# Sample attention in a decoder step: bias summed as a 65th element, probabilities scaled by ScalarE

**Profile.** How to read it: one execution, slowest core, us unless ns; L and a number is a source line. 1 busy time by engine, 2 the same in 40 slices (tenths; PEclk the granted TensorE clock), 3 DMA queues, 4 the chain that set the end, 5 groups by cost and what they waited for, 6 DMA issues and landing times.

```text
span 1877.2 us, 33035 instructions
## 1 busy us (share of the span) xinstructions
PE 1790.7 (95%) x14516; PEld 1694.0 (90%) x14516; DVE 1002.3 (53%) x1060; ACT 875.7 (47%) x1016; POOL 774.7 (41%) x227
## 2 busy tenths in 40 slices
PE   8999989999979999999999978999999999899997
PEld 7888879999969999888989868999998888799997
DVE  4344454775386753545555555776343444367743
ACT  4455545443454444444444445443454555444443
POOL 4554545555215554321122101355364554545541
PEclk9999999999989999999999989999999999999999
DMA  8777854555434556746545532454667777535552
GB/s 273 245 239 268 292 196 159 183 177 165 132 106 160 179 175 208 217 154 167 165 141 165 150 86 90 147 179 159 211 207 278 239 253 270 192 133 179 179 180 84
DMA packets 306037, 346.36 MB, mean 185 GB/s; under 512 B 7847, under 2 KB 269479, under 8 KB 305887
## 3 DMA queue, kind: packets, MB, share of 16 engines
q1 hardware_dynamic: 257968, 260.36, 43.4%
q10 hardware_dynamic: 47927, 83.90, 12.6%
HBM read 299.66 MB, written 44.82 MB: 184 GB/s over the span
## 4 chain that ended last, share of the span: by engine, by line
PE 85%; DVE 8%; ACT 3%; issue 2%; DMA 1%; ACTq 1%; DVEq 0%; PEldq 0%
PE acc L1471 22%; PE acc L1472 21%; PE acc L1478 21%; PE mix L1613 2%; PE mix L1878 2%; PE mix L1533 1%; PE acc L1499 1%; PE acc L1500 1%; DVE w_lo L924 1%; PE mix L1602 1%; PE acc L1505 1%; PE mix L1631 1%; PE mix L1851 1%; DMA st<-in_state_ret_dram 1%; ACT w_hi L434 1%
## 5 line engine op out<-in xcount | busy, mean ns | idle before, releaser
L1377 POOL TENSOR_TENSOR w_lo<-raw,w_hi 128x2048 fp32r<-128x2048 f32 (+2 forms) x162 | 690.5, 4268 | 677.2 <-ACT w_hi L434 677.2
L1471 PE MATMUL acc<-g_hi,w_hi 128*128 128x264 f32 x2544 | 639.8, 290 | 8.6 <-DVE gate L1161 2.9
L1472 PE MATMUL acc<-g_lo,w_hi 128*128 128x264 f32 x2544 | 628.6, 284 | 0.0
L434 ACT ACTIVATE w_hi<-raw 128x2048 fp32r<-128x2048 f32 (+3 forms) x260 | 455.8, 1755 | 165.3 <-PE acc L1478 80.5
L924 DVE TENSOR_TENSOR w_lo<-raw,w_hi 128x2048 fp32r<-128x2048 f32 (+2 forms) x98 | 381.2, 3890 | 265.9 <-ACT w_hi L434 265.9
L1471 PEld LDWEIGHTS acc<-g_hi,w_hi 128*128 128x128 f32 x2544 | 479.2, 188 | 21.2 <-issue 16.4
L1472 PEld LDWEIGHTS acc<-g_lo,w_hi 128*128 128x128 f32 x2544 | 481.8, 189 | 1.3
L1478 PE MATMUL acc<-g_hi,w_lo 128*128 128x264 f32 x2544 | 342.3, 285 | 0.6 <-POOL w_lo L1377 0.6
L1478 PEld LDWEIGHTS acc<-g_hi,w_lo 128*128 128x128 f32 x2544 | 325.2, 188 | 3.2 <-issue 1.3
L1411 POOL TENSOR_TENSOR h_lo<-hid,h_hi 128x528 fp32r<-128x528 f32 x44 | 59.2, 1345 | 332.7 <-ACT h_hi L706 332.7
L1471 PE MATMUL acc<-h_hi,w_hi 128*128 128x264 f32 x664 | 164.1, 284 | 0.0
(11 more groups left out here) (244 smaller groups left out, 2290.8 us busy)
## 6 DMA issues: line engine op xcount, KB each, us to landing
raw<-in_w_ffn_in_dram SPq DMA_DIRECT2D x88, 1024.0 KB, 5.2
raw<-in_w_in_ret_dram SPq DMA_DIRECT2D x48, 1024.0 KB, 6.7
raw<-in_w_in_attn_dram SPq DMA_DIRECT2D x36, 1024.0 KB, 5.4
st<-in_state_ret_dram ACTq DMA_DIRECT2D x64, 512.0 KB, 6.5
out_dram<-st ACTq DMA_DIRECT2D x64, 512.0 KB, 6.8
raw<-in_w_ffn_out_dram SPq DMA_DIRECT2D x32, 768.0 KB, 4.3
raw<-in_w_ffn_out_dram SPq DMA_DIRECT2D x32, 640.0 KB, 4.4
raw<-in_w_out_ret_dram SPq DMA_DIRECT2D x16, 1024.0 KB, 8.7
```

The costliest lines, as they stand in the source:

```text
L434: A(w_hi[:, u % SPL, 0:size[u]], raw[:, u % RAW, 0:size[u]], ACT.Copy).then_inc(hi_split, 1)
L1377: TT(w_lo[:, u % SPL, 0:size[u]], raw[:, u % RAW, 0:size[u]], w_hi[:, u % SPL, 0:size[u]].bitcast(F32), ALU.subtract).then_inc(lo_by_pool, 1)
L1471: MM(out, wh, x_hi[:, ks[k], :], start=first and k == 0, stop=False)
L1472: MM(out, wh, x_lo[:, ks[k], :], start=False, stop=False)
```

**Old kernel.**

- time, median of 3: 1881.92 us (1880.67 to 1886.67)
- profiled execution: time, span: 1879.04 us, 1877.2 us
- busy: TensorE, VectorE, ScalarE, GpSimd: 95%, 53%, 47%, 41% of the span
- chain that ended last: TensorE 85%, VectorE 8%, ScalarE 3%
- bias added to the samples' scores (L1265, 128x64), 4 times: 0.22 to 3.17 us
- probabilities scaled by VectorE (L1282, 32x256), 4 times: 0.34, 0.34 and 4.10 us (minimum, median, maximum)
- granted TensorE clock, 965 to 975 us: 0.66 (1.00 in the ten us before)

**Computes.**

```python
def dilated_gather_decode(q, kv_new, kv_cache, dil, n_keys, slopes):
    ...
    s = (jnp.einsum('bthe,btkhe->bthk', q, kvg[:, :, :, 0]) * (ATT_DH ** -0.5)
         - slopes[:, None] * (dil * kk).astype(jnp.float32)[None, :])
    s = jnp.where((idx >= 0)[None, :, None, :], s, NEG_INF)
    m = jnp.max(s, axis=-1)
    p = jnp.exp(s - m[..., None])
    l = jnp.sum(p, axis=-1)
    o = jnp.einsum('bthk,btkhe->bthe', p, kvg[:, :, :, 1]) / l[..., None]
    return o, m, l

def attn_mixer(xn, kv_caches, w_in, w_out):
    ...
    for gi, (w, d) in enumerate(ATT_GROUPS):
        ...
    m_all = jnp.stack(ms)
    wts = jnp.stack(ls) * jnp.exp(m_all - jnp.max(m_all, axis=0))
    o = jnp.einsum('gblh,gblhe->blhe', wts, jnp.stack(outs)) / jnp.sum(wts, axis=0)[..., None]
    return o.reshape(B, L, D_MODEL).astype(xn.dtype) @ w_out, new_kv
```

**Change tried.** The products of a sample's query and keys are laid down with a stride of 65, and the bias is copied into the 65th place of each group by ScalarE once a quad, in step 1, behind `hi` and the copy of `qsel`; VectorE's sum then takes 65 elements, and the addition of the bias at the end of step 4 is gone. The first sum of a quad waits for the copy (`d_biased`). VectorE's scaling of the probabilities at the end of step 5 becomes a scaled copy on ScalarE in step 6, for which VectorE leaves the reciprocal (`d_inverse`). In steps n < 36 that copy stands at the head of step 6, ahead of `hi`; in the last quad (n = 42) it stands where `decode` is called, behind `exps`.

```diff
--- before.py
+++ after.py
@@ -298,6 +298,7 @@
         av = sq[:, 0:2, :]
         akrow = sq[:, 4:6, 0:UC]
         dprod = sq[:, 2:4, 0:UC]
+        dsum = sq[:, 2:4, 0:4 * 65].rearrange("p x (h e) -> p x h e", h=4)
         dP, dst = sq[0:32, 6, 0:UC], sq[0:32, 7, 2 * P:2 * P + 4]
         dS = sq[:, 7, 0:64].rearrange("p (x b h) -> p x b h", x=2, b=DECB)
         dPT = sq[:, 7, 64:128].rearrange("p (x n) -> p x n", x=2)
@@ -368,7 +369,7 @@
             sem("sc_done"), sem("sc_biased"), sem("max_ready"), sem("p_exp"), sem("rl_ready"), sem("p_ready"))
         pt_done, pt_ready, pv_done, pv_read = sem("pt_done"), sem("pt_ready"), sem("pv_done"), sem("pv_read")
         qr_turned, qs_hi, qs_ready, qsel_ready = sem("qr_turned"), sem("qs_hi"), sem("qs_ready"), sem("qsel_ready")
-        q_staged = sem("q_staged")
+        q_staged, d_biased, d_inverse = sem("q_staged"), sem("d_biased"), sem("d_inverse")
         qb_done, qb_read, ds_ready, ds_turned, dmax_ready, dp_exp, dp_ready, dpt_done, dpt_ready, dpv_done, \
             dpv_read = (sem("qb_done"), sem("qb_read"), sem("ds_ready"), sem("ds_turned"), sem("dmax_ready"),
                         sem("dp_exp"), sem("dp_ready"), sem("dpt_done"), sem("dpt_ready"), sem("dpv_done"),
@@ -804,6 +805,13 @@
                         at = 9 * P + 2 * AH + 16 * s
                         A(qsel[:].rearrange("p b (j r) -> p (b j) r", j=8),
                           tatt[:, at:at + 16].unsqueeze(2).broadcast_to([P, 16, 16]), ACT.Copy).then_inc(qsel_ready, 1)
+                    if s == 1:
+                        if quad:
+                            act.wait_ge(dpv_done, 2 * quad)
+                        A(dsum[:, :, :, 64], dbias[:, :, 4 * quad:4 * quad + 4], ACT.Copy).then_inc(d_biased, 1)
+                    if s == 6:
+                        act.wait_ge(d_inverse, quad + 1)
+                        A(dP, dP, ACT.Copy, scale=dst[:, 2:3]).then_inc(dp_ready, 1)
                     if s == 5:
                         act.wait_ge(dmax_ready, quad + 1)
                         A(dP, mix[0:32, 2, 0:2 * P], ACT.Exp, bias=dst[:, 0:1], accum_out=dst[:, 1:2])\
@@ -826,9 +834,11 @@
 
                 for n in range(36):
                     quad, s = n // 9, n % 9
+                    if quad and s == 6:
+                        decode(quad - 1, s)
                     if n:
                         hi(u0 + n + 2)
-                    if quad:
+                    if quad and s != 6:
                         decode(quad - 1, s)
                     if round_at(n - 1) is not None:
                         scaled(round_at(n - 1))
@@ -1255,15 +1265,17 @@
                     if 1 <= s <= 4:
                         for b in [2 * s - 2 + part for part in parts]:
                             dve.wait_ge(qb_done, 8 * q + b + 1)
-                            TT(dprod, kc[:, b], mix[:, 2 + b % 2, :].rearrange("p (x n) -> p x n", x=2), ALU.mult)\
+                            TT(dsum[:, :, :, 0:64], kc[:, b].rearrange("p x (h e) -> p x h e", h=4),
+                               mix[:, 2 + b % 2, :].rearrange("p (x h e) -> p x h e", x=2, h=4), ALU.mult)\
                                 .then_inc(qb_read, 1)
+                            if b == 0:
+                                dve.wait_ge(d_biased, q + 1)
                             dve.wait_ge(qb_read, 8 * q + b + 1)
-                            link(nc.vector.tensor_reduce(dS[:, :, b, :],
-                                                         dprod.rearrange("p x (h e) -> p x h e", h=4),
-                                                         AX.X, ALU.add))
-                    if s == 4 and 1 in parts:
-                        TT(dS, dS, dbias[:, :, 4 * q:4 * q + 4].unsqueeze(2).broadcast_to([P, 2, DECB, 4]),
-                           ALU.add).then_inc(ds_ready, 1)
+                            ins = nc.vector.tensor_reduce(dS[:, :, b, :], dsum, AX.X, ALU.add)
+                            if b < DECB - 1:
+                                link(ins)
+                            else:
+                                ins.then_inc(ds_ready, 1)
                     if s == 5 and 0 in parts:
                         dve.wait_ge(ds_turned, q + 1)
                         nc.vector.tensor_reduce(dst[:, 0:1], mix[0:32, 2, 0:2 * P], AX.X, ALU.max, negate=True)\
@@ -1278,8 +1290,7 @@
                 def decode_end(q, s):
                     if s == 5:
                         dve.wait_ge(dp_exp, q + 1)
-                        link(nc.vector.reciprocal(dst[:, 2:3], dst[:, 1:2]))
-                        TS(dP, dP, dst[:, 2:3], None, ALU.mult).then_inc(dp_ready, 1)
+                        nc.vector.reciprocal(dst[:, 2:3], dst[:, 1:2]).then_inc(d_inverse, 1)
                     if s == 7:
                         dve.wait_ge(dpv_done, 2 * q + 1)
                         nc.vector.tensor_copy(dprod, mix[:, 2, :].rearrange("p (x n) -> p x n", x=2))\
```

**Effect.** The kernel needs nearly the same time, 0.45% more.

The changed kernel takes 1890.15 us (median of 5, 1887.25 to 1892.54) against 1881.92 us: the ratio is 1.0045, with a 95% interval of 1.0034 to 1.0057, so about 8 us slower. The profiled execution of the changed kernel has a span of 1885.4 us, 8.2 us more than before. Both profiled executions (1879.04 and 1887.25 us) were faster than the medians, so what the traces add up to holds for these two executions.

What follows compares the result with a forecast made beforehand. TensorE, 95% busy, was taken to bound the attention layer. A gain of about 8 us against 11 us of waits and 5 of clock made it about 8 us slower: 1890 us, range 1883 to 1897.

Steps and rivals of the forecast that it cites:

- the clock term: Attention layer, behind the new waits: clock may drop, another 2 us each in two quads, some in the last; 5 us in all.
- The gain: Attention layer, steps 4 and 5: without bias addition and VectorE's scaling, waits and lowered clock come back, about 8 us.
- The wait for the bias copy: Step 1, first sum behind `hi` and `qsel`: 2.1 us lost in two quads, perhaps 1.4 between, 0.6 in the last.
- The wait for the scaled copy in the last quad: Last quad, copy behind `exps`: turn of the probabilities moves from 1127.59 to about 1131.1, 3.4 us.
- The sum: Whole kernel: 11 us of waits and 5 of clock against the gain, net about 8 us slower.
- The other side: New waits leave the clock up, half absorbed by following steps' slack: gain 8 against 6, 1880 us; no chance of its own.

**Why the prediction was right in its sum, and where a step was off.**

The main cause: two copies of 0.20 and 0.49 us were put behind long operations in ScalarE's in-order list, and TensorE, which bounds the kernel, waited for what hung on them. With both moved ahead of those operations and nothing else changed, the kernel took 1874.90 us instead of 1890.15 us, which is under the 1881.92 us of the kernel before. The forecast was 1890 us, for a net loss of 8 us: 16 us lost by waits and clock, 8 us won by taking the two operations off VectorE. The mechanism was right, the clock term was too large, and the total was met partly by luck.

- *The gain, forecast at about 8 us.* Right in its sum, with parts that missed in opposite directions. In the kernel before, the 128x64 bias addition on VectorE took 0.22 us in two quads (a quad is four heads) and 3.17 us in two others, and the 32x256 scaling 0.34 us three times and 4.10 us once. At the three long ones the layer got shorter by 1.88, 4.70 and 1.90 us, 8.5 us together. Of this 6.8 us came at the waits themselves, where the forecast had 5.2, and 1.72 us in the step behind the scaling, where TensorE had run at a lowered clock and the forecast had 2.5. The long instances end when a GpSimd subtraction ends (VectorE's addition at 864.92 us, GpSimd's operation at 864.83 us; the scaling at 964.38 us, GpSimd's at 964.24 us). The Trainium skill, on the page SBUF — State Buffer, section "Who interferes with whom", says that a VectorE instruction with two inputs in SBUF contends with a GpSimd instruction that reads SBUF, and that a reduction doesn't. The trace agrees: the addition, with two such inputs, lasted until GpSimd was done, while all 32 reductions took 0.69 us, also the one that began at 861.03 us with GpSimd at work. The scaling has only one tensor as input besides its factor, so for it the runs show no more than the two ends 0.14 us apart. No run took GpSimd's operation away; that it stretched the two operations is read from these times. If so, it is why folding the addition into the reduction gives back more than its own 0.22 us.
- *The wait for the bias copy, forecast at 2.1 us in two quads, 1.4 between and 0.6 at the end.* Right: VectorE sat idle for 2.09 us before the first sum, the layer grew by 2.07 and 2.06 us in the second and fourth quad and by 1.53 us in the third, and the last quad's sum waited 0.59 us. With this copy alone put ahead of the rounding, the kernel took 1881.65 us, 8.5 us less than the changed one.
- *The wait for the scaled copy in the last quad, forecast at 3.4 us, and 0.3 us where the other quads turn their probabilities.* Right: TensorE waited 3.58 us, and 0.3 us elsewhere; the two times that the forecast named, 1127.59 and 1131.1 us, are in fact 3.5 us apart. With this copy alone put ahead of the exponentials the kernel took 1885.48 us, 4.7 us less than the changed one.
- *The clock behind the new waits, forecast at 5 us: this is the term that was mis-sized.* The prediction counted on idle time of 3.1 us and about 2 us of clock behind it in two quads, and some more in the last. TensorE's idle time there was 2.6 us, in three pieces of 0.25, 0.96 and 1.37 us. In the changed kernel's profile the clock fell behind it in the second quad (1.53 us) and behind the wait in the last quad (2.05 us, shown by filling that wait with matmuls), but not in the fourth quad, whose waits were the same: 3.6 us in all. It isn't settled by the kernel's order alone: two other executions with the same late bias copy had a fall in the fourth quad of 1.51 us each.
- *The sum.* From the attention layer's first projections to its output projection the profiled executions differ by 5.4 us (355.14 against 349.75 us), not 8. Of the 2.6 us between, 1.4 are the clock term, 0.9 a gain larger than the forecast (8.9 us with the small ones), and 0.3 waits of 10.7 us where the forecast had 11 (its own parts add up to 10.5). The other 2.8 us of the profiled difference lie in layers that the change leaves alone, 0.8 ahead of the attention layer and 2.0 behind it. Those behind go with the clock of the last retention layer: over the same work it averaged 0.87 to 0.90 in the changed kernel and the two variants of it that lost 2.0 to 2.4 us there, and 0.93 in the kernel before and in the two variants that lost 0.2 to 0.4. Whether the change has a part in that is open. So the forecast time was met partly by an amount that it had not reasoned out.
- *The other side, 1880 us if slack absorbed half of the waits.* Little was absorbed: each 2.09 us of VectorE's idle time came back as 2.06 to 2.07 us of the layer in the two quads where VectorE had a subtraction of its own to do in that step, and as 1.53 us in the one where it had none.

**What to carry to other kernels.**

When work moves to an engine with room, look for what stands ahead of it in that engine's list, and for what waits for it: 0.20 us behind operations of 1.90 and 0.40 us cost 2.1 us on the engine that bounds the kernel, and the same 0.20 us ahead of them cost 0.11 us at most. An operation that lasts 0.22 us in some places and 3.17 us in others is a candidate for removal at more than its own price; check what else ran at that moment. And where the same code is written twice, as a loop and as its tail, place the moved operation in both: here the tail kept the old order, and that alone was worth 4.7 us.

**What the runs showed of the hardware.**

That the same idle time need not bring the same clock: behind waits of 0.25, 0.96 and 1.37 us, where the fourth quad takes its first sums, the changed kernel's profile keeps the granted clock (the eighth column) at 1.00:

```profile
1020.00:1025.00 5.00, 5.00 (x44) 5.00 (x43) 3.60 (x7) 2.82 (x4) 1.57 (x1) 1.00 0.39 136
1025.00:1030.00 5.00, 5.00 (x38) 4.34 (x37) 1.10 (x4) 1.96 (x4) 3.02 (x1) 1.00 0.22 48
```

The kernel with only the scaled copy early, with the same three waits, shows this:

```profile
1021.00:1025.00 4.00, 3.01 (x17) 2.72 (x18) 2.05 (x5) 1.30 (x2) 0.00 (x0) 0.83 0.66 223
1025.00:1030.00 5.00, 5.00 (x36) 5.00 (x35) 2.66 (x4) 2.44 (x4) 2.90 (x1) 0.80 0.10 31
```

A mean of 0.80 is a mix of full clock (2.4 GHz) and half clock (1.2 GHz). A price for the clock behind a wait is thus an average over executions: at this place it was 0 in one profile and 1.51 us in two, and at the same place of the second quad 1.5 us in two and 2.54 us in one.
